# Router weights ahead of the time-step slice, time steps projected the other way round, router row sums added before TensorE

## The edit

The router weights are loaded ahead of the time-step slice instead of behind the first gate slice. The time steps are computed before u tile 5, with the 48 weight columns stationary and the 512 tokens moving (8 matmuls); ScalarE copies the result and four transposes turn it back after u tile 5. The place of u tiles 4 and 5 is therefore released by the seventh signal of `u_ps` instead of the sixth. GpSimd adds the 8 blocks of scaled router weights in three steps, and one matmul takes the place of 8.

```
--- before.py
+++ after.py
@@ -259,6 +259,8 @@
         gstage = S.take(512)
         xraw0 = S.take(4, SEQ + CONV - 1)
         toep_raw = S.take(512, parts=2 * S5_K)
+        dt_rows = xraw0[0:2 * HEADS, 1, 2:2 + SEQ]
+        wr_sums = xraw0[:, 2, 2:2 + 7 * 2 * EXPERTS].rearrange("p (r k e) -> p r k e", r=2, k=7)
         ang, ang_half = y5[:, 0:LEVELS * 2 * GP], gstage[:, 0:LEVELS * 2 * GP]
 
 
@@ -420,7 +422,7 @@
             def released(i):
 
                 if i < FIRST_GATE:
-                    return (s.u_ps, U_SLICES[i + 1]) if i < 3 else (s.dt_ps, 1)
+                    return s.u_ps, (1, 4, 7, 6)[i]
                 if i < FIRST_XBC:
                     return s.gate_ps, TT * (i - FIRST_GATE + 1)
                 if i < FIRST_Z:
@@ -466,8 +468,9 @@
                         dst = y_dram.rearrange("(g b k) t c -> b t k g c", b=2, k=S5_K)[b, t, :, QB * q:QB * q + QB, :]
                         sp.dma_start(dst, y5[r0:r0 + S5_K].rearrange("p (g c) -> p g c", g=QB)).then_inc(s.y5_stored, 16)
 
-            slices(0, FIRST_GATE + 1)
+            slices(0, 3)
             sp.dma_start(w_r[:, 0], A["w_router"][0].rearrange("(k p) e -> p k e", p=P)).then_inc(s.wr_loaded, 16)
+            slices(3, FIRST_GATE + 1)
 
             sp.wait_ge(s.u_stored, 16 * (S5_W // P))
             for b in range(2):
@@ -645,6 +648,10 @@
             pool.wait_ge(s.wr_loaded, 16)
             n.link(pool.tensor_tensor(w_r[:, 1], w_r[:, 0], last(ln1_cols[:, 1], EXPERTS), ALU.mult))
             pool.tensor_tensor(w_r[:, 0], w_r[:, 0], last(ln1_cols[:, 0], EXPERTS), ALU.mult).then_inc(s.wr_scaled, 1)
+            pool.wait_ge(s.wr_scaled, 1)
+            n.link(pool.tensor_tensor(wr_sums[:, :, 3:7], w_r[:, :, 0:4], w_r[:, :, 4:8], ALU.add))
+            n.link(pool.tensor_tensor(wr_sums[:, :, 1:3], wr_sums[:, :, 3:5], wr_sums[:, :, 5:7], ALU.add))
+            pool.tensor_tensor(wr_sums[:, :, 0], wr_sums[:, :, 1], wr_sums[:, :, 2], ALU.add).then_inc(s.wr_scaled, 1)
 
             pool.wait_ge(s.rot_ready, 1)
             powers(fine, 0)
@@ -760,10 +767,13 @@
             f(small[:, 6], small[:, 4], ACT.Sin, scale=0.5).then_inc(s.tanh_sin_done, 1)
 
             for c in range(S5_W // P):
-                act.wait_ge(s.u_ps, c + 1)
+                if c == 5:
+                    act.wait_ge(s.u_ps, 6)
+                    f(dt_rows, ps[0:2 * HEADS, 5, :], ACT.Copy).then_inc(s.u_copied, 1)
+                act.wait_ge(s.u_ps, c + 1 + c // 5)
                 f(uT[:, c, :].rearrange("p (s c) -> p c s", s=T), ps[:, c % 2, :].rearrange("p (c s) -> p c s", s=T),
                   ACT.Copy).then_inc(s.u_copied, 1)
-                act.wait_ge(s.u_copied, c + 1)
+                act.wait_ge(s.u_copied, c + 1 + c // 5)
                 act.dma_start(u_dram[P * c:P * (c + 1)], uT[:, c, :].rearrange("p (s c) -> p s c", s=T)).then_inc(s.u_stored, 16)
                 if c == 3:
 
@@ -1112,6 +1122,11 @@
             for i in range(S5_W // P):
                 if i in U_SLICES:
                     w, i0 = slice_wait(), i
+                if i == 5:
+                    w_dt = slice_wait()
+                    for k in range(KT):
+                        r = mm(ps[0:2 * HEADS, 5, :], w_dt[:, k, 0:2 * HEADS], xT[:, k, :], k == 0, k == KT - 1)
+                    r.then_inc(s.u_ps, 1)
                 if i == 1:
                     parameters_transposed()
                 if i >= 2:
@@ -1120,10 +1135,9 @@
                     r = mm(ps[:, i % 2, :], w[:, k, P * (i - i0):P * (i - i0) + P], xT[:, k, :], k == 0, k == KT - 1)
                 r.then_inc(s.u_ps, 1)
 
-            w = slice_wait()
+            pe.wait_ge(s.u_copied, 6)
             for c in range(TT):
-                for k in range(KT):
-                    r = mm(ps[:, 5, 48 * c:48 * c + 48], xT[:, k, P * c:P * c + P], w[:, k, 0:48], k == 0, k == KT - 1)
+                r = pe.transpose(ps[:, 5, 48 * c:48 * c + 48], dt_rows[:, P * c:P * c + P], ident[0:2 * HEADS, 0:2 * HEADS])
             r.then_inc(s.dt_ps, 1)
             gate_w = [None]
 
@@ -1145,13 +1159,11 @@
                     r = mm(ps[:, bank, :], gate_w[0][:, k, P * j:P * j + P], xT[:, k, :], k == 0, k == KT - 1)
                 r.then_inc(s.gate_ps, 1)
 
-            pe.wait_ge(s.u_copied, 6)
+            pe.wait_ge(s.u_copied, 7)
             for t in range(2):
                 gate(t, t % 2)
-            pe.wait_ge(s.wr_scaled, 1)
-            for k in range(KT):
-                r = mm(ps[:, 7, 0:2 * EXPERTS].rearrange("p (r e) -> p r e", r=2), ones, w_r[:, :, k, :], k == 0, k == KT - 1)
-            r.then_inc(s.rows_ps, 1)
+            pe.wait_ge(s.wr_scaled, 2)
+            mm(ps[:, 7, 0:2 * EXPERTS].rearrange("p (r e) -> p r e", r=2), ones, wr_sums[:, :, 0], True, True).then_inc(s.rows_ps, 1)
             pe.wait_ge(s.da_ready, 1)
             H = HEADS
             for i, (m, c0) in enumerate(((m_le, 0), (m_ge, H), (m_gt, 0), (m_lt, H))):
```

## The computation

```
proj = h @ w_in                          # [z | xBC | dt_fwd,dt_bwd | u_s5 | gate_a,gate_b]
dt   = softplus(dt_raw + dt_bias)        # 48 columns of proj: 24 heads, two directions
y_a  = ssd_branch(z, xBC, dt, ...)       # chunked scans with decay exp(cumsum(dt * a))
y_b  = s5_branch(u, ...)                 # u: 768 columns of proj, complex diagonal state
h    = LN(alpha*h + (sigmoid(gate_a)*y_a + sigmoid(gate_b)*y_b) @ w_o)
aff  = softmax(h @ w_router)             # 16 experts, w_router is 1024 x 16
out  = LN(alpha*h + expert_choice_swiglu(h, aff, w_e1, w_e3, w_e2))
```

## The kernel as it stood

| what | value |
|---|---|
| median of three runs | 2079.97 us |
| profiled execution | 2080.56 us, span 2078.6 us |
| PE (TensorE matmul) busy | 1898.2 us, 91% of the span |
| DVE / ACT / POOL busy | 651.5 / 399.2 / 252.2 us |
| chain that ended last | PE 50%, DMA 38%, DVE 2%, ACT 2% |
| DMA | 638.14 MB, 307 GB/s; about 430 GB/s in the expert stage |
| w_in slices of 2048 KB, issue to landing | 8.6 us median of 9 |
| one stretch of that chain on PE, from 324.06 us | 64 passes over 512 columns in 27.53 us |
| granted TensorE clock, 56 to 58, 58 to 60, 60 to 70, 70 to 72 us | 1.00, 0.95, 0.50, 0.99 |

### One profiled run, no edit

How to read it: one execution, slowest core, us unless ns; L and a number is a source line. 1 busy time by engine, 2 the same in 40 slices (tenths; PEclk the granted TensorE clock), 3 DMA queues, 4 the chain that set the end, 5 groups by cost and what they waited for, 6 DMA issues and landing times.

```text
span 2078.6 us, 19810 instructions
## 1 busy us (share of the span) xinstructions
PE 1898.2 (91%) x8310; PEld 906.2 (44%) x8310; DVE 651.5 (31%) x1149; ACT 399.2 (19%) x717; POOL 252.2 (12%) x268
## 2 busy tenths in 40 slices
PE   8999999999999997999889888988988988978987
PEld 4656554466678753333323333333332333323332
DVE  6599766588865443001000100100100100100103
ACT  1444312289810021000000000000000000000001
POOL 1786500065300000000000000000000000000001
PEclk9899999999999998999999999999999999999999
DMA  5632313143332586999999999999999999999995
GB/s 149 134 95 59 116 54 113 51 132 122 122 142 91 203 330 263 406 430 432 431 429 436 430 433 429 431 429 431 435 434 430 429 430 431 432 431 433 430 423 220
DMA packets 78952, 638.14 MB, mean 307 GB/s; under 512 B 19932, under 2 KB 33680, under 8 KB 60816
## 3 DMA queue, kind: packets, MB, share of 16 engines
q1 hardware_dynamic: 66224, 628.99, 73.9%
q10 hardware_dynamic: 12640, 7.89, 1.3%
HBM read 626.98 MB, written 9.88 MB: 306 GB/s over the span
## 4 chain that ended last, share of the span: by engine, by line
PE 50%; DMA 38%; DVE 2%; ACT 2%; issue 0%; SPq 0%; DVEq 0%
PE ps L1078 49%; DMA arena<-in_w_e 38%; ACT arena L727 1%; ACT L727 0%; PE ps L1554 0%; PE ps L1189 0%; DVE arena L2191 0%; DVE arena L2156 0%; PE ps L1252 0%; PE ps L1307 0%; DVE arena L2185 0%; DVE arena L2091 0%; DVE arena L2093 0%; PE ps L1442 0%; PE ps L1413 0%
## 5 line engine op out<-in xcount | busy, mean ns | idle before, releaser
L1078 PE MATMUL ps<-arena 128*64 128x512 f32 (+9 forms) x7712 | 1823.0, 527 | 140.1 <-DMA arena<-in_w_e 126.4
L1078 PEld LDWEIGHTS ps<-arena 128*64 128x64 f32 (+2 forms) x7712 | 835.5, 159 | 1094.9 <-issue 906.0
L727 ACT ACTIVATE arena<-ps 128x512 f32<-128x512 f32 (+5 forms) x314 | 174.6, 582 | 1564.3 <-PE ps L1078 964.6
L2156 DVE TENSOR_TENSOR arena<-arena,ps 128x512 f32<-128x512 f32 (+1 forms) x48 | 30.2, 644 | 690.6 <-PE ps L1078 690.6
L719 POOL TENSOR_TENSOR arena<-arena 128x1024 f32<-128x1024 f32 x3 | 7.0, 2349 | 1351.5 <-ACT arena L727 1351.5
L2165 DVE TENSOR_TENSOR arena<-arena,ps 128x512 f32<-128x512 f32 x48 | 33.1, 690 | 406.1 <-PE ps L1078 406.1
L727 ACT ACTIVATE arena<-arena 128x128 f32<-128x128 f32 (+10 forms) x261 | 117.9, 509 | 66.9 <-DVE arena L2115 19.0
L727 ACT ACT_TABLE_LOAD x74 | 94.9, 1283 | 26.3 <-issue 21.6
L1869 DVE SCALAR_TENSOR_TENSOR arena<-arena 128x512 f32<-128x512 f32 x80 | 63.5, 794 | 2.8
L679 POOL TENSOR_TENSOR arena<-arena 128x768 f32<-128x768 f32 x16 | 28.5, 1779 | 176.4 <-PE ps L1252 125.4
L1554 PE MATMUL ps<-arena 128*128 128x128 f32 x176 | 25.7, 295 | 7.0 <-DVE arena L2156 5.8
(11 more groups left out here) (208 smaller groups left out, 709.4 us busy)
## 6 DMA issues: line engine op xcount, KB each, us to landing
arena<-in_w_e SPq DMA_DIRECT2D x76, 5632.0 KB, 29.2
arena<-in_w_e SPq DMA_DIRECT2D x15, 2816.0 KB, 25.9
arena<-in_w_e SPq DMA_DIRECT2D x26, 1408.0 KB, 15.0
arena<-in_w_in SPq DMA_DIRECT2D x9, 2048.0 KB, 8.6
arena<-in_w_e SPq DMA_DIRECT2D x12, 1536.0 KB, 15.6
arena<-cumulative_scratch SPq DMA_DIRECT2D x16, 768.0 KB, 5.0
arena<-in_w_in SPq DMA_DIRECT2D x5, 1536.0 KB, 6.5
arena<-in_w_out_ssd SPq DMA_DIRECT2D x4, 1536.0 KB, 7.0
```

The costliest lines, as they stand in the source:

```text
L727: return act.activation(out, in_, func, **kw)
L1078: return pe.matmul(out, lhsT, rhs, start=a, stop=z)
L2156: tt(o, o, ps[:, 3 + i, 0:w], ALU.mult).then_inc(s.hid_ready, 1)
```

## Measured

Run time stayed within half a per cent, up by 0.22%.

The changed kernel takes 2084.95 us (median of 14 runs, 2080.87 to 2091.0) against 2081.24 us for the kernel before, measured again beside it (14 runs, among them the three whose median was 2079.97). The ratio is 1.0022, 95% interval 1.0013 to 1.0031: slower by 2.7 to 6.5 us. The profiled execution took 2083.63 us, span 2081.6.

The account below looks back on a forecast made before the run. TensorE, going through tiles in order, was taken as the limit up to about 320 us. Load 5.5 us less row sums 1.6 gave 3.9; less 2.5 give-back, net 1.4 slower: 2081.4 us, range 2078.0 to 2084.5.

Parts of the forecast that it names:

- the give-back: Before the loop: early router weights make VectorE ready 0.8 us sooner than now, so TensorE's later wait swallows 2.5 us.
- The exposed load: First gate slice, loadable only when u tile 5 is done: TensorE idles about 8 us, gates start at 71.3, 5.5 later.
- The smaller terms ahead of it: Ahead of the decay sums: time steps 6.9 us instead of 9.9, row sums about 0.3 instead of 1.9, saving 1.6.
- The path after that: From the gates to the loop: after the row sums, the loss is 5.5 - 1.6 = 3.9 us.
- TensorE's 2.48 us wait at 156 us: TensorE waiting for VectorE: with VectorE limited by TensorE instead, this wait was to swallow part of the 3.9 us delay.
- Carried unchanged through the rest: After the wait at 156 us: the net delay of 1.4 us persists through the remaining kernel.
- The way it was said to end slower, about 2085 us: If VectorE's own work keeps the wait at 156 us, all 3.9 us and longer low clock count; slower by over 0.2%: 0.14.
- longer low clock: After TensorE's idle time: low clock lasts longer in the slower case; otherwise expected to move later at the same cost.

## Looking back

### Why the prediction was wrong

It said 2081.4 us (2078.0 to 2084.5), 1.4 us slower than the 2079.97 known then, no change to speak of. It came out at 2084.95, 3.7 us (2.7 to 6.5) or 0.22% slower than the 2081.24 measured beside it. Of the miss, 1.3 us are the kernel before, which measured higher the second time. The main cause is that u tile 5 was moved behind the time steps. The first gate slice may be loaded only once tile 5 has released its place, so that load was issued at 63.19 us instead of 55.85 with only four small transposes left to cover it, and TensorE waited 8.54 us for it. With the time steps put back behind tile 5 and everything else of the change kept, that wait was 0.49 us and the kernel took 2079.5 us; with only the order changed in the kernel before, it took 2091.35 us against 2081.25.

The prediction had seen this load and priced it. The step that failed is the give-back that it set against it: 2.5 us, of which the traces show 0.3. A second term, a wait of ScalarE worth 2.2 us, was not in its sum. In the two traces the changed kernel is late by 6.29 us when the gates start, 4.74 at the transposes of the decay sums, 6.96 at the loop's first states, 6.55 at the last product group of these, 6.29 at VectorE's first step and 6.27 at the second round of the loop.

The steps one by one:

- **The exposed load, right, size a little low.** Predicted: the load of the first gate slice is no longer covered, and the gates start at 71.3 us, 5.5 us later. Measured: 72.08, 6.3 later (u tile 5 ended at 63.1 us, the load took 8.9). The Trainium skill, "DMA: Bandwidth & Descriptors", section "Rules for kernel authors", says to issue a transfer early, compute, and wait for it late. The trace agrees: the same 2 MB load was hidden under 9.9 us of time steps and cost 8.54 us of TensorE once they stood ahead of it.
- **The smaller terms ahead of it, right.** The time steps took 7.1 us (predicted 6.9, from 9.9), the row sums 0.3 (predicted 0.3). At the transposes of the decay sums TensorE is 91.25 - 86.51 = 4.7 us late, 6.3 - 1.6, where the prediction had 3.9. But most of the 2.8 us saved in the time steps are the clock and not the new form: the 9.9 us were measured with the clock at 0.50 from 60 us on, and the same 64 passes of 48 columns, most of them at full clock, took 7.7 us with only the order changed and 7.9 with the router weights alone loaded early.
- **The path after that, incomplete.** The prediction took the decay sums for the last thing ahead of the loop. ScalarE must also stage gate tile 1 first, for which the store of gate tile 0 has to be out. Behind the late slice load came the reads of the u tiles and the second gate slice, and the store, issued into that traffic, took 11.2 us instead of the 7.4 before. ScalarE waited 2.27 us, so the loop's first states came 6.96 us late, 2.2 more than the decay sums. With gate tile 1 staged in a buffer of its own in the changed kernel, that wait was gone and the stretch from gates to states took 22.0 us instead of 23.9. A queue of its own did not get the store past that traffic: the Trainium skill, the same page, section "Issuing engines are not separate DMA queues", says that DMAs run on the same 16 engines and interleave whichever engine issued them. The trace agrees: the next such store, issued with the loads done, took 2.5 us.
- **The give-back, wrong, and the step that failed.** The prediction read VectorE's 4.7 us wait, put down to GpSimd's tables, as the price of those tables, and let their earlier start swallow TensorE's 2.48 us wait at 156 us. But VectorE waited for two things, the tables and TensorE's states, and the line names only the one that came last. In the kernel before, VectorE's step began 2.31 us after the last product group of its states had begun (97.06 against 94.75 us). In the changed kernel, with the first table done at 87.6 us, it was 2.05 us (103.35 against 101.30), and in the five other traces 2.04 or 2.05. The tables cost 0.26 us. With the router weights alone loaded early VectorE's step came only 0.9 us sooner, and the time was 2080.03 against 2081.25 us, no difference shown. A wait of 4.7 us was worth 0.3, since the next releaser stood right behind the first.
- **TensorE's 2.48 us wait at 156 us had no slack to give.** The prediction took TensorE for the limit up to about 320 us. Between VectorE's first step and the second round of the loop it is VectorE, busy 57.8 of the 59.4 us, before and after. From that step to the second round it took 59.38 us in the kernel before and 59.36 in the changed one, 59.36 to 59.38 in all seven traces. So TensorE's wait (2.48 us before, 2.23 after) is only the end of VectorE's stretch, and the second round moves with VectorE's first step.
- **Carried unchanged through the rest: true to the expert stage in these two traces.** The delay is 6.27 us at the second round of the loop and 6.26 at the first expert weights. In the two profiled spans only 3.0 is left, but the expert stage is the same code with the same waits for weights, and its length was 1359.1 to 1362.4 us in seven profiled executions of kernels that differ only ahead of it; these two happen to be its ends. The 6.3 us of the traces lie inside the 2.7 to 6.5 us of the runs, near the upper end; why their medians differ by only 3.7 is not shown.
- **The way it was said to end slower, about 2085 us, came true in part.** It was to happen if VectorE, held by its own work, kept the wait at 156 us. VectorE's own work does fill the stretch up to that wait, but it began 6.3 us late because TensorE's states were late; the 2085 also left out ScalarE's wait. Its longer low clock did not come: 0.50 to 0.51 from 66 to 76 us, about 10 us, as before from 60 to 70. That it would move later with the idle time, at the same cost, was right for the gates: 19.2 us from them to the decay sums against 20.7, the difference being the row sums.

The clock around the wait in the changed kernel, TensorE by windows: span, busy us (count), granted clock, DMA share, GB/s. TensorE stood idle from 63.5 us; the clock fell to its half level before it started again and was back to full at 76.

```profile
62.00:64.00 2.00, 1.53 (x7) 1.00 0.00 0
64.00:66.00 2.00, 0.00 (x0) 0.93 0.85 229
66.00:68.00 2.00, 0.00 (x0) 0.50 1.02 356
...
74.00:76.00 2.00, 2.00 (x4) 0.51 1.31 105
76.00:78.00 2.00, 2.00 (x6) 1.00 1.30 103
```

That the kernel can gain from the shorter time steps and row sums showed only with both waits removed. With the time steps behind tile 5 the decay sums came 4.4 us sooner than in the kernel before, all but 0.3 of it lost to the gate store (2079.5 us); with gate tile 1 staged in a buffer of its own as well, the states started 4.8 us sooner and the kernel took 2077.03 us against 2081.66, ratio 0.9975 (0.9962 to 0.9988). In both traces 1.9 us of this came with the clock: TensorE ran from the gates to the decay sums at 1.00, 17.25 us, where the kernel before had 0.50 up to 70 us. No run separates that from the shorter work.

### What to carry to other kernels

When work is reordered, ask of each piece which buffer its end releases and which transfer waits for that: a piece that covers a load must stay between the release and the use. A wait for several things is worth only the distance to the second latest releaser; before pricing its removal, find when the others were ready. Nor can a wait for an engine that works nearly without a pause swallow a delay, since it moves with that engine's first step. And a shorter stretch is worth nothing until the next wait behind it, here a single staging buffer, is known to have slack.

### What the runs showed of the hardware

In all three traces with the time steps in their old form, the granted clock fell to 0.50 during their 64 passes of 48 columns, with TensorE busy (from 60 us on in the kernel before). In the four traces with the weights stationary and 512 columns moving, it was 1.00 throughout the time steps and fell, if at all up to 96 us, while TensorE waited: at 66 us in the changed kernel, in a wait that began at 63.5.

Low-clock stretches of TensorE also appear at places that no edit touched. At the start of the scan stage, behind a chain of short VectorE steps, the kernel with the router weights alone loaded early ran TensorE at 0.51 to 0.63 from 430 to 438 us, where the kernel before had 1.00 at the same place; the same 58 passes took 16.40 us there and 13.42 before. Of the seven traces, four took 16.35 to 16.40 us and three 13.42, the kernel before and the changed one among the three. So 3 us came or went ahead of the expert stage, as much as the effects sought here; with one trace of each kernel, it is not shown whether they go with the kernel or with the execution. The windows (span, busy us, granted clock, DMA share, GB/s), before first:

```profile
426.00:432.00 6.00, 3.89 (x13) 1.00 0.02 8
432.00:436.00 4.00, 3.87 (x21) 1.00 0.43 156
```

```profile
430.00:434.00 4.00, 2.98 (x10) 0.63 0.24 84
434.00:438.00 4.00, 4.00 (x13) 0.51 0.42 113
```

The gate store depends on what else the DMA engines move: the same 256 KB took 2.5 us with the loads done and 7.4 to 11.2 us beside the reads of the u tiles and a 2 MB slice.
